# Grid attention of the second block: row maximum and exponentials read the scores in PSUM, without a copy by VectorE

### What is the reference?

```python
def dense_mixer(q, k, v):            # q: (B, L, 8, 128), k and v: (B, L, 2, 128)
    ...
    def one_block(qi):
        s = jnp.einsum('bqkgd,bskd->bkgqs', qi, k).astype(jnp.float32)
        p = jax.nn.softmax(s, axis=-1).astype(v.dtype)
        return jnp.einsum('bkgqs,bskd->bqkgd', p, v)

def c_mixer(u, w_qkv, qg, kg, w_out, cos, sin):
    ...
    return dense_mixer(q, k, v) @ w_out
# after it: h = h + mix, rmsnorm, and h = h + square(relu(u @ w_ff1)) @ w_ff2
```

### What was edited?

The copy to `probs` is gone. The row maximum reads the scores in PSUM, and so does the exponential, which writes `probs`. The scores of step i (from the second on) wait until the exponentials of step i-1 are done. The wait that keeps a `probs` buffer from being overwritten moves from VectorE to ScalarE, and asks for the transposes of step 0 (three buffers), where it asked for those of two steps earlier.

```diff
 # TensorE, scores of step i
                     for hd in range(GRP):
-                        if i > 0:
-                            pe.wait_ge(s_taken, GRP * (base - ATT_BASE[0] + i - 1) + hd + 1)
+                        if i > 0 and hd == 0:
+                            pe.wait_ge(s_exp, base + i)
                         ins = mm(ps[0:tile_rows(t), hd, 0:LT], q(t, g, hd), k(g), True, True)
 # ScalarE, exponentials of step i
                     act.wait_ge(s_ready, base + i + 1)
+                    if which == 1 and i >= 2:
+                        act.wait_ge(pT_mm, base + max(i - 2, 1))
...
-                        ins = act.activation(probs[i % 3][0:r, hd, :], probs[i % 3][0:r, hd, :], ACT.Exp,
+                        ins = act.activation(probs[i % 3][0:r, hd, :], ps[0:r, hd, 0:LT] if which else probs[i % 3][0:r, hd, :], ACT.Exp,
                                              bias=nm2[0:r, c:c + 1], accum_out=sm2[0:r, c:c + 1])
 # VectorE, maxima of step i
-                    if which == 1 and i >= 2:
-
-                        dve.wait_ge(pT_mm, base + i - 1)
...
-                        dve.tensor_copy(probs[i % 3][0:r, :, :], ps[0:r, 0:4, 0:LT]).then_inc(s_taken, GRP)
-                        dve.wait_ge(s_taken, GRP * (base - ATT_BASE[0] + i + 1))
-                        link(dve.tensor_reduce(mx2[0:r, c], probs[i % 3][0:r, :, :], AX.X, ALU.max))
+                        link(dve.tensor_reduce(mx2[0:r, c], ps[0:r, 0:4, 0:LT], AX.X, ALU.max))
```

### Where does the old version spend its time?

The page is one execution under the profiler, slowest core; times in us unless marked ns, Lnnn a source line. Parts: engine busy times, 40 slices in busy tenths (PEclk is TensorE's granted clock), DMA queues, the critical chain, the costliest instruction groups (busy, mean ns, idle before and its releaser), DMA issues.

```text
span 1776.7 us, 23241 instructions
## 1 busy us (share of the span) xinstructions
PE 1643.6 (93%) x9377; PEld 1167.7 (66%) x9379; DVE 810.3 (46%) x1677; ACT 534.8 (30%) x992; POOL 0.5 (0%) x7
## 2 busy tenths in 40 slices
PE   7978999998899999989879979998899989799998
PEld 5856544343377754434337557997899984489998
DVE  6986311010334630101026276777566544656665
ACT  3444111111124411111122354232444431544442
POOL 0000000000000000000000000000000000000000
PEclk9988999999999999999999998999999999999999
DMA  9433489999933448999990000204444434203551
GB/s 326 155 118 111 159 326 392 396 393 392 349 119 111 148 168 325 393 395 394 392 356 16 1 1 1 96 1 154 179 156 150 167 126 166 87 9 135 189 189 71
DMA packets 153356, 347.07 MB, mean 195 GB/s; under 512 B 8240, under 2 KB 15280, under 8 KB 153280
## 3 DMA queue, kind: packets, MB, share of 16 engines
q1 hardware_dynamic: 145904, 338.28, 51.5%
q10 hardware_dynamic: 7376, 7.74, 1.4%
HBM read 344.96 MB, written 1.05 MB: 195 GB/s over the span
## 4 chain that ended last, share of the span: by engine, by line
PE 73%; DMA 11%; DVE 8%; ACT 3%; issue 2%; SPq 2%; ACTq 0%; DVEq 0%
PE ps L776 71%; DMA ring<-in_w_up 9%; SPq L681 2%; DVE ring L2189 2%; DVE bias L2195 1%; DMA ring<-in_w_ff 1%; DMA ring<-in_w_in 1%; PE ps L1255 1%; PE ps L783 1%; DVE ring_r L2189 1%; ACT arena L1617 0%; DVE ring L2195 0%; DVE arena L2195 0%; DVE arena L2189 0%; DVE h L2189 0%
## 5 line engine op out<-in xcount | busy, mean ns | idle before, releaser
L776 PE MATMUL ps<-ring,arena 128*64 128x512 f32 (+6 forms) x1728 | 383.9, 581 | 26.3 <-DMA ring<-in_w_up 17.5
L776 PE MATMUL ps<-arena_r,ring_r 128*128 128x272 f32 (+1 forms) x1152 | 328.1, 285 | 0.0
L776 PEld LDWEIGHTS ps<-ring,arena 128*64 128x64 f32 (+2 forms) x1728 | 138.4, 143 | 254.4 <-issue 248.5
L1617 ACT ACTIVATE arena<-ps 128x512 f32<-128x512 f32 (+6 forms) x193 | 86.7, 482 | 497.0 <-PE ps L776 276.4
L776 PEld LDWEIGHTS ps<-arena_r,ring_r 128*128 128x128 f32 x1152 | 217.4, 189 | 0.0
L776 PE MATMUL ps<-arena_r,ff_hi_r 128*128 128x272 f32 (+1 forms) x1056 | 205.3, 286 | 2.8 <-DVE hT L2189 2.8
L776 PE MATMUL ps<-arena_r,y_r 128*128 128x272 f32 (+1 forms) x592 | 164.0, 288 | 11.0 <-DVE h_r L2189 5.5
L776 PEld LDWEIGHTS ps<-arena_r,ff_hi_r 128*128 128x128 f32 x1056 | 166.9, 189 | 3.5 <-DVE hT L2189 3.2
L776 PE MATMUL ps<-h_r,y_r 128*128 128x272 f32 (+1 forms) x528 | 151.1, 286 | 0.0
L776 PE MATMUL ps<-arena 128*128 128x512 f32 (+8 forms) x514 | 125.4, 414 | 10.5 <-ACT arena L1617 5.8
L776 PE MATMUL ps<-ring,hT 128*128 128x512 f32 (+2 forms) x320 | 121.4, 536 | 7.2 <-DMA ring<-in_w_in 3.1
(11 more groups left out here) (302 smaller groups left out, 1971.4 us busy)
## 6 DMA issues: line engine op xcount, KB each, us to landing
ring<-in_w_down SPq DMA_DIRECT2D x32, 2048.0 KB, 14.5
ring<-in_w_gate SPq DMA_DIRECT2D x32, 2048.0 KB, 17.2
ring<-in_w_up SPq DMA_DIRECT2D x32, 2048.0 KB, 19.2
ring<-in_w_ff SPq DMA_DIRECT2D x32, 2048.0 KB, 9.4
ring<-in_w_in SPq DMA_DIRECT2D x8, 2048.0 KB, 19.5
ring<-in_w_in_ab SPq DMA_DIRECT2D x5, 2048.0 KB, 12.7
ring<-in_w_o SPq DMA_DIRECT2D x4, 2048.0 KB, 10.4
ring<-in_ple_gate SPq DMA_DIRECT2D x4, 2048.0 KB, 7.8
```

Source lines behind the costliest of these rows:

```text
L776: return pe.matmul(o, lhsT, rhs, start=a, stop=z)
L1617: return act.activation(o, i, ACT.Copy, scale=scale)
```

### What were the times without the change?

| What | Before |
|---|---|
| median of three runs | 1781.08 us |
| profiled execution | 1778.51 us, span 1776.7 us |
| PE busy in the span | 1643.6 us (93%) |
| DVE busy | 810.3 us (46%) |
| ACT busy | 534.8 us (30%) |
| mean granted TensorE clock | 0.977 of full |
| L2653, copy of the scores, x4 | 5.2 us busy, 1292 ns each |
| L2655, row maxima, x4 | 5.1 us busy, 1286 ns each |
| copies of a step's transposes to SBUF by ACT | 1.54 us |
| value products of a step on PE | 2.93 us |
| the four steps, first scores to last value products | 1518.67 to 1554.14 us of the span |

### What was expected?

The prediction took a chain of single operations, with no engine full, to bound grid attention (the stage, four steps, about 35 us). Waiting 4.9, ScalarE's order 0.6 (together 5.5) and slow TensorE 0.7 us gave 1787.3 us, range 1784.5 to 1790.0.

### Did it help?

The kernel now needs 0.54% more time.

The change made the kernel slower: 1790.18 us, the median of four executions (1788.19 to 1792.1), against 1780.34 us for the kernel before (four executions), a ratio of 1.0054 with a 95% interval of 1.0042 to 1.0066.

| Part of the span | Before | After | Difference |
|---|---|---|---|
| profiled execution | 1778.51 us | 1788.19 us | +9.68 |
| span | 1776.7 us | 1786.4 us | +9.7 |
| start of the first scores | 1518.67 us | 1521.16 us | +2.49 |
| first scores to end of the last value products | 35.47 us | 42.61 us | +7.14 |
| from there to the end | 222.56 us | 222.63 us | +0.07 |

What follows compares the result with a forecast made beforehand.

Steps and rivals of the forecast that it cites:

- TensorE's order: In grid attention, scores of step i+1 queue ahead of transposes of step i-1; first transposes were to start 4.7 us later.
- The step on the wait: In grid attention, scores wait for the previous step's exponentials, with transposes behind: 4.9 us, plus 0.6 for ScalarE's order, 5.5 us.
- The step that failed in size: In grid attention, TensorE idles 3 to 4 us before three score groups: up to 0.8 us each, 0.7 counted in all.
- The way to the other side: In grid attention, three copies come off the chain: about 1777.2 us; chance of faster by over 0.2% was 0.04.
- the delay reached the end whole: Behind grid attention TensorE works almost without gaps, so whatever the stage gains or loses should reach the kernel's end whole.

### Why the prediction of a slower kernel was right in its direction and short in its size

**What it was.** The prediction was 1787.3 us, slower by about 6 us: 5.5 us because the next scores wait for the exponentials with the transposes behind them, and 0.7 us because TensorE would be slow after idling. The median came out 1790.18 us (interval of the ratio 1.0042 to 1.0066), slower by about 10 us and 0.2 us above the upper end of the stated range.

**The main cause: scores hold their PSUM banks until the exponentials have read them.** Before the change a copy of 1.29 us freed the banks, and scores of the next step ran beside maximum and exponentials. After it they wait for both: TensorE waited for the exponentials 2.61, 3.70 and 3.48 us ahead of three groups of scores, and the stage from first scores to last value products grew from 35.47 to 42.61 us, though VectorE had 5 us less to do. With the scores of step 1 in four other banks, so that two of the three waits were gone (and the first transposes waited 1.8 us in their place), the kernel took 1781.37 us, ratio 1.0001 to the kernel before: no loss left. It kept TensorE's order, the reading from PSUM and the moved wait for a `probs` buffer, so none of these makes the loss without the waits. With the wait alone put into the kernel before, and every copy kept, it took 1796.06 us, ratio 1.0088. The change lies between: the wait, with the lower clock behind it, less what the dropped copies give back. The Trainium skill's page "Perfetto Trace Analysis", section Matmuls, says that independent groups of matmuls should rotate through different PSUM banks, so that the reading of one group overlaps the next; the run with the other banks agrees, with its 1.0001 against 1.0054.

**The step on the wait was right, its size too large.** It was given 5.5 us. With TensorE kept at work in the waits by unused matmuls that fit into them, so that its clock stayed full, the stage took 39.33 us: the wait by itself cost 3.86 us there. A part of the difference is an error in adding up: the terms that the prediction lists, each at its own size, lead to scores of step 2 at 1533.9 us and third transposes at 1545.5, not 1534.2 and 1546.2, and so to 4.8 us. The prediction also counted 2.1 us for a step's four exponentials; the chain through them showed 1.86 to 2.00 us, as one took 482 ns from PSUM and 509 ns from SBUF. And it put transposes and value products end to end, where the next group on TensorE begins 0.1 to 0.2 us before the modelled end of the one ahead of it.

**The step that failed in size was the clock.** The prediction had the sign: a group of scores after 2.52 us of idling had taken 2.94 us, and 2.10 in the loop, so it allowed up to 0.8 us for each of three groups and counted 0.7 in all, without a reason for so little. But the group that it took as its measure had run at full clock in part: its window in the trace of the kernel before has a granted clock of 0.70 (the third figure from the end).

```profile
1518.60:1521.60 3.00, 2.93 (x9) 2.19 (x10) 2.77 (x7) 0.01 (x1) 0.00 (x0) 0.70 1.04 403
```

After the change two groups ran at 0.56 and took 3.79 and 3.52 us, 3.1 us more than two of 2.10. The same stage with the clock held by unused matmuls is 3.28 us shorter, and that kernel took 1783.86 us, ratio 1.0021 (1.0011 to 1.0030) against the change's 1.0054. The Trainium skill's page "TensorE: Matmul & The Clock Gate", section What's actually happening, has it in a sentence: "the default state is throttled, and activity releases the throttle"; the traces agree, with 0.56 behind waits of 2.6 and 3.7 us and 1.00 where waits were filled down to about 1 us, though a third group of the change ran at 1.00 behind 3.48 us. The wait was put 1.6 us too high and the clock 2.6 us too low (0.7 against 3.28); that the sum of 6.2 us lies near the 7.1 us of the traced stage is luck.

**TensorE's order was a small part, as far as the traces show.** The prediction said that waiting scores hold up transposes behind them. Those did start 18.1 us after the first scores instead of 10.8. With the transposes put ahead of the scores they started after 13.7 us, but the scores of step 3 then came 1.2 us later and the stage took 42.65 us, as long as before that swap. In that trace the transposes ran at a lower clock too (1.98 and 2.79 us); at the lengths of a full clock the stage would be about 38.3 us, an estimate, against 39.33 us with the old order and the clock held. By this estimate the order is worth about 1 us. By its median, 1785.79 us (ratio 1.0024), that kernel is better than the change by more than this; no trace shows where.

**What was left out.** Nothing ahead of the stage was changed, and the prediction put nothing there; yet in the two traces the first scores start 2.5 us later after the change. A further trace of the unchanged kernel has them at 1518.91 us, like the first; the five traces of kernels that read PSUM have them at 1520.1 to 1521.9 us. The delay builds up in the first 685 us (2.45 us there), far ahead of the stage; a cause was not found. What the traced stage explains is 7.1 us, just under the interval of the ratio (7.5 to 11.8 us of 1780). The other three executions of the changed kernel were granted a mean clock of 0.971 to 0.972 against 0.975 in the traced one, so a third group of scores may have run slow in them, as it did (3.56 us) in the run with unused matmuls ahead of the first two only; no trace of the change shows it.

**What held.** From the end of the stage to the end of the kernel both took 222.6 us, so the delay reached the end whole. The way to the other side, in which the wait hides behind transposes and divisions, did not come about: TensorE stood idle for 9.8 us ahead of three groups of scores.

### What carries over to other kernels?

A copy out of PSUM can do more than move data: here it gave the banks back early. Before dropping one, compare the copy's time with that of all the readers that then hold the banks, and count the groups of matmuls that wait; with other banks for one group of four the dropped copy cost nothing here (ratio 1.0001), and without them some 10 us in 1780. And where a chain makes TensorE wait as here (2.6 to 3.7 us), look at the clock granted to the matmuls behind the wait, and price them at the lower level as well as the wait.

### What did the runs show of the hardware that was not expected?

- Behind 2.61 and 3.70 us of idling the next groups of matmuls ran at a granted clock of 0.56, but it did not fall each time: after the change the third group ran at 1.00 behind 3.48 us of idling, and behind the same 3.48 us it ran at 0.55 and took 3.56 us in the run with unused matmuls ahead of the first two.
- Unused matmuls ahead of a wait paid here. Of 512 columns in float32, two took 1.88 us, fitted into a wait of 2.6 us and brought the next scores from 3.79 down to 2.10 us. Four and six, of 3.60 and 5.31 us in waits of 2.6 and 3.7, overran them and still put the work 1.4 us ahead of the change, until a third group with none ahead of it took 3.56 us.
- The Trainium skill's page "Perfetto Trace Analysis", section Optimizing Scalar/DVE Operations, puts an operation's access overhead at about 93 ns on SBUF and 51 on PSUM for ScalarE, and at 60 and 125 ns for VectorE. ScalarE agrees in direction: 482 ns for an exponential of 128x272 from PSUM, 509 from SBUF. VectorE's maximum over 128x1088 took 1292 ns from PSUM and 1286 from SBUF, a difference of 6 ns, not 65; here the measurement decides.
